# A two-layer mixture-of-experts kernel on one Trainium2 core: third pair's weights ahead, rows in quarters, a shorter first pair

## Chip, cores and metric

One core of a Trainium2 chip runs the whole program in one launch. The metric is the device time of that launch in microseconds (us), the median over runs. Engines are named as in the profile: PE is TensorE (PEld its weight loads), DVE is VectorE, ACT is ScalarE, POOL is GpSimd, and SP is SyncE, which issues most DMA transfers.

## The reference

The input is 256 tokens of width 1024. Two layers each run a mixer (a gated linear recurrence, latent attention and spatial gating side by side, then an output projection) and a mixture of experts; a third block with another attention follows. Only the mixture of experts is changed. All in float32:

```python
# N_GROUPS = 4, 8 experts per group, TOP_K = 2, D = 1024, D_EXPERT = 256
g_sel = top_1(g_logits + b_group)                  # one group of experts per token
e_local = top_2(e_logits[g_sel] + e_bias)          # two experts within it
weights = p_group * renormalised(p_expert)         # two gates per token
xi = x_pad[rows]                                   # the rows of one expert
h = silu(xi @ w1[e]) * (xi @ w3[e])                # w1, w3: 1024 x 256
out[rows] += (h @ w2[e]) * gate                    # w2: 256 x 1024
```

With 256 tokens and two experts for each there are 512 (token, expert) assignments over 32 experts.

## The kernel before

**Cells and pairs.** Each expert has a cell of 64 slots for its tokens. Two experts form a pair, which fills the 128 partitions; a layer walks 16 pairs (`PAIRS`), pair `q` using buffers of parity `par = q % 2`. A cell that overflows is handled behind the 16 pairs by code that is skipped when no cell does.

**Weights.** Six SBUF slots of 2 MB (`ring`) hold the weights. A pair takes three: `UP_LO` and `UP_HI` (the two halves, over the 1024 inputs, of `w1` and `w3` of both experts) and `DOWN` (`w2` of both). Even pairs use slots 2, 3, 4, odd pairs 5, 0, 1. SP runs `load_pair` in pair order: it waits until a slot's `freed` semaphore says that the last user is done, then issues four transfers for an upper slot or two for `DOWN`. The mixer's six input units and two halves of `w_out` pass through the same slots before the pairs do. `UP_LO` is freed by the first matmul of the second half of the up product, `UP_HI` by the transposes behind it, `DOWN` by the transposes behind the down product.

**Rows.** `x` is stored to DRAM as `x_store`. For each pair from 1 on, POOL's `fetch` issues one indirect DMA, which reads 128 rows of 4 KB at `rows_at` into `x_rows[par]`; slots without a token hold an index out of bounds. Pair 0 is gathered by matmuls with one-hot columns instead.

**One pair on PE** (`expert_pair`, L907 on): wait for `y_ready` (bank 5 read out); up product (L935, 32 matmul records, half of them for each upper slot) into bank 5; `gather(0)`, four transposes of the next pair's rows into bank 4 (L875); `combine(..., 0)`, which adds the pair before into the accumulators in banks 0 to 3 through one-hot matmuls on three bfloat16 parts (L886); two transposes of `hidden` (L952); `combine(..., 1)`; down product into banks 5 and 6 (L964); `gather(1)`, four more transposes. In pair 0 the combine works on zeros that POOL's memsets wrote.

**The other engines in a pair.** ACT: `silu` from bank 5 (L1687), then the first bfloat16 part of each half of the down result (L1694). DVE: the one-hot of the pair (`pair_hot`), `hidden`, `gain_half(0)` (the row gain applied to four gathered transposes, L2037), `turned` (a copy of the transposed hidden), then `split_rows`, the remaining parts of the result, with `gain_half(1)` between.

**Ahead of the pairs** DVE's `route` chooses experts and slots; PE's `by_slot` makes the tables, `gates_by_slot` runs inside the up product of pair 0. While this goes on SP has loaded pairs 0 and 1 into the ring.

Of the kernel before, what the change touches and what calls it, by code (L numbers as in the profile page):

```python
# [21 lines left out]
P = 128  # L22
# [18 lines left out]
NO_TOKEN = 256.0  # L41
FFN_AT = 11
# [5 lines left out]
          if h * M_DIM < 128 * (c + 1) and 128 * c < (h + 1) * M_DIM]  # L48
# [7 lines left out]
UNIT_COLS = [(0, 384), (384, 768), (1536, 1960), (1960, 2472), (1152, 1536), (768, 1152)]  # L56
UNIT_ORDER = (2, 3, 4, 5, 0, 1)
FIRST_ORDER = (2, 3, 0, 1, 4, 5)
# [9 lines left out]
                ("zeros", 2 * P), ("token", NT), ("row_limit", 1), ("piece", 6)]  # L68
# [69 lines left out]
def constant_table():  # L138
# [18 lines left out]
        "row_limit": np.where(p == 0, SEQ - 1.0, NO_TOKEN),  # L157
# [42 lines left out]
def program(nc, io, out, mixer=True, second=True):  # L200
    with ExitStack() as ctx:
# [51 lines left out]
        def nxt(*shape):  # L253
# [22 lines left out]
        counts_bf = nxt(P).bitcast(BF16).rearrange("p (a s) -> p a s", a=2)  # L276
        lane_work = nxt(NT, 2, NE)
# [3 lines left out]
        first_hot = xf[:, :, :, :].rearrange("p t k i -> p (t k i)")[:, 0:NT * P]\  # L281
            .rearrange("p (t e s) -> p t e s", t=NT, e=2)
# [5 lines left out]
        rows_at = nxt(PAIRS).bitcast(I32)  # L288
        over_rows_at = nxt(OVER_PAIRS).bitcast(I32)
# [14 lines left out]
        y_rest = nxt(2, HALF)  # L304
        biased = nxt(NT, NE)

# [48 lines left out]
        rope_work = place(square_at, 4, NT * A_HEADS, ROPE // 2)  # L355
        conv_w = nxt(2 * M_TILES, 5)
# [20 lines left out]
        second_end = at[0]  # L377
        at[0] = 0
# [38 lines left out]
        loaded_positions = sem("loaded_positions")  # L417
# [9 lines left out]
        gate_ln = sem("gate_ln")  # L427
        log_f_ready = sem("log_f_ready")
        gelu_ready = sem("gelu_ready")
# [4 lines left out]
        decay_done = sem("decay_done")  # L434
        conv_ready = sem("conv_ready")
        conv_act = sem("conv_act")
# [39 lines left out]
        for i, name in enumerate(SECOND_UNITS):  # L476
            used2[i % RING] += 1
            unit2[name] = (i % RING, used2[i % RING])
# [42 lines left out]
        LAYER_ROWS = [16 * (PAIRS // 2 - 1), 16 * (PAIRS // 2)]  # L521
# [6 lines left out]
        rows_known = sem("rows_known")  # L528
        stored = sem("stored")

        PAIR_SEMS = ("turn_done", "gathered", "xg_ready", "up_done", "silu_ready",
                     "hidden_ready", "turned_ready", "down_done", "high_ready", "y_ready", "low_ready", "vec")

        def pair_sems(tag):
# [16 lines left out]
        over_free = [{s: extra_freed[l][of_pair[s]] if s in DOWN else None for s in range(RING)}  # L551
                     for l in range(DEPTH)]
        OVER_BYTES = 160

        mixer_uses = [2 if s < 2 else 1 for s in range(RING)] if mixer else [0] * RING
        layer_uses = [b + PAIRS // 2 for b in mixer_uses]
        pair_bytes = [32 if s in DOWN else 64 for s in range(RING)]
        layer_lands = [16 * b + PAIRS // 2 * n for b, n in zip(mixer_uses, pair_bytes)]
# [11 lines left out]
        store_row = x_store.rearrange("(t p) d -> p t d", p=P)  # L570

# [4 lines left out]
        def _(sp):  # L576
# [4 lines left out]
            for half in range(2):  # L581
                c0, c1 = UNIT_COLS[2]
                sp.dma_start(unit_view(2, c1 - c0)[:, 4 * half:4 * half + 4, :],
                             io["w_in"][0, half * HALF:(half + 1) * HALF, c0:c1].rearrange("(k p) n -> p k n", p=P))\
                  .then_inc(loaded_half if half == 0 else landed[2], 16)
                if half == 0:
                    sp.dma_start(x[:, 1, :], io["x"][0, P:2 * P, :]).then_inc(loaded_x[1], 16)

            def load_pair(l, par, experts, lands, frees, used):

                for h, s in ((0, UP_LO[par]), (1, UP_HI[par])):

                    sp.wait_ge(frees[s], used(s))
                    for w, name in ((0, "w1"), (1, "w3")):
                        for i, e in enumerate(experts):
                            src = io[name][l, bass.ds(e, 1)].rearrange(
                                "o (p k) f -> p (o k f)", p=P)[:, h * 1024:(h + 1) * 1024]
                            sp.dma_start(up_view(s)[:, i, w].rearrange("p k f -> p (k f)"), src)\  # L598
                              .then_inc(lands[s], 16)
                s = DOWN[par]  # L600
                sp.wait_ge(frees[s], used(s))
                for i, e in enumerate(experts):
                    src = io["w2"][l, bass.ds(e, 1)].rearrange("o (p c) n -> p (o c n)", p=P)
                    sp.dma_start(down_view(s)[:, i].rearrange("p c n -> p (c n)"), src).then_inc(lands[s], 16)  # L604

# [31 lines left out]
            for l in range(DEPTH):  # L637
                if mixer:
                    order = UNIT_ORDER if l else FIRST_ORDER
# [17 lines left out]
                with sp.Fori(0, PAIRS // 2) as j:  # L657
                    for par in range(2):
                        load_pair(l, par, [4 * j + 2 * par, 4 * j + (2 * par + 1)], landed, freed,
                                  lambda s: j + (l * layer_uses[s] + mixer_uses[s] + 1))  # L660
# [3 lines left out]
                with sp.If(n_over > 0):  # L664
# [9 lines left out]
                    sp.wait_ge(extra_sums[l], OVER_PAIRS + 1)  # L674
# [54 lines left out]
        def _(pool):  # L729
# [6 lines left out]
            def rstd_of(dst, sums, n, signal):  # L736
# [8 lines left out]
                .then_inc(loaded_positions, 16)  # L745
# [9 lines left out]

            last_row = pool.to_reg(SEQ - 1)
# [6 lines left out]
            for l in range(DEPTH):  # L763
# [58 lines left out]
                pool.memset(y_words[:, 1, :], 0.0)  # L822
                step(pool.memset(onehot_words[:, 1, :], 0.0))
# [12 lines left out]

                def fetch(pair, at, land):

                    pool.indirect_dma_start(x_rows[:, pair % 2, :], None, x_store,  # L839
                                            bass.IndirectOffsetOnAxis(at[:, pair:pair + 1], 0),  # L840
                                            bounds_check=last_row, oob_is_err=False).then_inc(land, 16)

                pool.wait_ge(rows_stored, 32 * (l + 1))
                pool.wait_ge(rows_known, l + 1)
                for pair in range(1, PAIRS):
                    if pair >= 2:

                        pool.wait_ge(main["gathered"], 2 * (l * PAIRS + pair - 1))
# [3 lines left out]
                with pool.If(n_over > 0):  # L852
                    pool.wait_ge(main["gathered"], 2 * (l + 1) * PAIRS)
                    pool.wait_ge(extra_slots[l], OVER_PAIRS + 1)
                    for pair in range(OVER_PAIRS):
                        if pair >= 2:
                            pool.wait_ge(extra[l]["gathered"], 2 * (pair - 1))
                        fetch(pair, over_rows_at, extra_rows[l])
                        pool.wait_ge(extra_rows[l], 16 * (pair + 1))
# [10 lines left out]
        def _(pe):  # L870
            def gather(half, buf, S, dst, release=None):

                for i in range(4):
                    k = 4 * half + i
                    ins = pe.transpose(dst[:, i * P:(i + 1) * P],  # L875
                                       x_rows[:, buf, :].rearrange("p (i k) -> p k i", k=KD)[:, k, :], ident)
                    if release is not None and i == 0:

                        ins.then_inc(release, 1)
                ins.then_inc(S["gathered"], 1)  # L880

# [18 lines left out]
            def close_banks(l):  # L900

                q = (l + 1) * PAIRS - 1
                for t in range(NT):
                    for n in range(2):
# [4 lines left out]
                        if t == 0 and n == 0:  # L909

                            ins.then_inc(freed[DOWN[1]], 1)
                        else:
                            ins.then_inc(acc_done, 2 if t == 0 else 1)

            def expert_pair(par, q, S, land, free, lands, fetched, rows, more=True, within_up=None):

                ahead = par == 0 or more
# [1850 lines left out]
```

## Time and profile before

| | us |
|---|---|
| median of 3 runs | 1050.5 |
| lowest and highest run | 1049.88, 1054.56 |
| span of the profiled execution | 1051.5 |
| PE busy, share of the span | 1031.5, 98% |
| DVE, ACT, POOL busy | 397.2, 279.3, 97.9 |

The profile is of one execution; it records its span from the first to the last instruction, 1051.5 us, 1.0 us over the median of the runs, and no other time of its own. Times in rows are us from the start of that span. In a timeline row come start, length, engine, line, operation, tiles, shape and count, and in brackets idle time before it with what ended it.

### The profile page before, as it was taken

To read this page: it belongs to the slowest core of one execution; us is meant where nothing else is said; L and a number is where in the kernel's file an instruction comes from. 1 tells how busy PE (TensorE), PEld (TensorE's weight loads), DVE (VectorE), ACT (ScalarE), POOL (GpSimd) and SP (SyncE) were. 2 spreads that over 40 slices of the span, in tenths; PEclk is the share of its full clock that TensorE was granted. 3 is DMA by queue.
4 is the path that set the end of the run, shared out by engine and by line. 5 is a ranking of instruction groups with operands and counts; after the bars stand their busy time and mean duration, and the time that the engine had idled before them with its cause. 6 is when DMAs were issued, how large, how long until landed. Compare 5 with 4: busy or idle time off the path is not lost.

```text
span 1051.5 us, 12900 instructions
## 1 busy us (share of the span) xinstructions
PE 1031.5 (98%) x4599; PEld 535.9 (51%) x4599; DVE 397.2 (38%) x970; ACT 279.3 (27%) x540; POOL 97.9 (9%) x144
## 2 busy tenths in 40 slices
PE   8999999999999999999999999999999999999998
PEld 4787654333333434777654333333334756855443
DVE  2362343443344441452343444344431221445221
ACT  4355331111111113354341111111112004565200
POOL 1320221000000002210220000000000200000000
PEclk9999999999999999999999999999999999999999
DMA  8646258999999997245258999999979626842000
GB/s 294 223 147 253 80 200 307 411 411 413 412 411 411 414 368 241 74 176 225 81 201 324 412 411 413 413 411 412 414 300 368 253 29 148 324 161 80 0 1 40
DMA packets 95325, 280.44 MB, mean 267 GB/s; under 512 B 15957, under 2 KB 29699, under 8 KB 86960
## 3 DMA queue, kind: packets, MB, share of 16 engines
q1 hardware_dynamic: 90208, 273.27, 68.5%
q0 software_dynamic: 5072, 6.56, 1.8%
q8 instruction: 29, 0.48, 0.2%
q14 instruction: 16, 0.13, 0.0%
HBM read 286.99 MB, written 4.72 MB: 277 GB/s over the span
## 4 chain that ended last, share of the span: by engine, by line
PE 88%; SPq 7%; DMA 2%; ACT 1%; issue 1%; DVE 1%; DVEq 0%; ACTq 0%
PE bank L935 17%; PE bank L1523 11%; PE bank L964 9%; PE bank L1051 9%; PE bank L886 6%; SPq L598 5%; PE bank L1254 5%; PE bank L1066 4%; PE bank L875 3%; PE bank L1501 3%; PE bank L1672 3%; PE bank L1541 3%; PE bank L1657 3%; DMA ring<-in_w 2%; SPq L604 1%
## 5 line engine op out<-in xcount | busy, mean ns | idle before, releaser
L935 PE MATMUL bank<-ring,arena 128*64 128x512 f32 x1024 | 228.5, 596 | 1.5 <-DMA ring<-in_w 1.5
L935 PEld LDWEIGHTS bank<-ring,arena 128*64 128x64 f32 x1024 | 71.1, 137 | 132.8 <-issue 124.1
L964 PE MATMUL bank<-ring,arena 128*64 128x512 f32 x512 | 116.9, 598 | 0.0
L1523 PE MATMUL bank<-ring,xfT 128*128 128x512 f32 x256 | 113.4, 596 | 0.0
L1051 PE MATMUL bank<-ring,xfT 128*128 128x384 f32 (+2 forms) x256 | 96.1, 526 | 2.5 <-DMA ring<-in_w_in 2.5
L886 PE MATMUL bank<-arena 128*128 128x512 bf16 x384 | 93.3, 379 | 0.0
L1694 ACT ACTIVATE arena<-bank 128x512 bf16<-128x512 f32 (+1 forms) x64 | 38.2, 597 | 190.4 <-PE bank L964 190.4
L2025 DVE TENSOR_TENSOR arena<-bank,arena 128x512 f32<-128x512 f32 x60 | 41.5, 691 | 119.4 <-ACT arena L1694 119.4
L1523 PEld LDWEIGHTS bank<-ring,xfT 128*128 128x128 f32 x256 | 47.4, 190 | 55.5 <-issue 55.0
L964 PEld LDWEIGHTS bank<-ring,arena 128*64 128x64 f32 x512 | 33.9, 136 | 68.4 <-issue 68.4
L1051 PEld LDWEIGHTS bank<-ring,xfT 128*128 128x128 f32 x256 | 47.7, 192 | 40.0 <-issue 26.6
L1687 ACT ACTIVATE arena<-bank,arena 128x256 f32<-128x256 f32 x32 | 15.2, 475 | 198.6 <-PE bank L935 198.5
L839 POOL DMA_INDIRECT arena<-x_store,arena x30 | 30.7, 1024 | 370.8 <-PE bank L875 355.3
L2046 DVE SCALAR_TENSOR_TENSOR arena<-arena,bank 128x256 f32<-128x256 f32 x32 | 15.4, 480 | 113.2 <-ACT arena L1687 113.2
L1254 PE MATMUL bank<-ring,xfT 128*128 128x512 f32 x128 | 57.4, 596 | 0.0
L875 PEld LDWEIGHTS bank<-consts,arena 128*128 128x128 f32 x240 | 31.3, 195 | 48.7 <-issue 48.7
L886 PEld LDWEIGHTS bank<-arena 128*128 128x128 bf16 x384 | 37.8, 99 | 32.5 <-issue 1.6
L1066 PE MATMUL bank<-xfT,ring 128*128 128x256 f32 x192 | 43.0, 380 | 0.0
L875 PE MATMUL bank<-consts,arena 128*128 128x128 f32 x240 | 42.7, 300 | 0.0
L2037 DVE TENSOR_TENSOR arena<-bank,row_gain 128x512 f32<-128x512 f32 x60 | 41.2, 687 | 3.5
L1066 PEld LDWEIGHTS bank<-xfT,ring 128*128 128x128 f32 x192 | 36.2, 190 | 5.3
L2031 DVE TENSOR_TENSOR arena<-arena 128x512 bf16<-128x512 f32 x60 | 38.5, 682 | 0.0
(383 smaller groups left out, 1161.6 us busy)
## 6 DMA issues: line engine op xcount, KB each, us to landing
ring<-in_w SPq DMA_DIRECT2D x256, 512.0 KB
ring<-in_w SPq DMA_DIRECT2D x64, 1024.0 KB, 12.7
ring<-in_w_in SPq DMA_DIRECT2D x14, 2048.0 KB, 19.8
ring<-in_w_in SPq DMA_DIRECT2D x8, 1536.0 KB, 13.9
ring<-in_w_out SPq DMA_DIRECT2D x6, 2048.0 KB
x_store<-x POOLq DMA_DIRECT2D x4, 512.0 KB, 6.1
ring<-in_w_up_moba SPq DMA_DIRECT2D x1, 2048.0 KB
ring<-in_w_up_sb SPq DMA_DIRECT2D x1, 2048.0 KB
```

What stands on the lines that cost most here:

```text
L598: sp.dma_start(up_view(s)[:, i, w].rearrange("p k f -> p (k f)"), src)\
L875: ins = pe.transpose(dst[:, i * P:(i + 1) * P], x_rows[:, buf, :].rearrange("p (i k) -> p k i", k=KD)[:, k, :], ident)
L886: ins = pe.matmul(bank[2 * t + n][:, :], onehotT[:, par, t * P:(t + 1) * P], y_parts[:, par, i, n, :], start=False, stop=False, skip_group ...
L935: ins = pe.matmul(bank[5][CELL * e:CELL * (e + 1), :], xg[:, par, 4 * h + k, at:at + CELL], view[:, e, :, k, :], start=(h == 0 and k == 0) ...
L964: ins = pe.matmul(bank[5 + n][CELL * e:CELL * (e + 1), :], turned[:, par, c, CELL * e:CELL * (e + 1)], down_view(s)[:, e, c, n * HALF:(n + ...
L1051: ins = pe.matmul(dst[:, 0:w], xfT[:, k, t * P:(t + 1) * P], unit_view(u, w)[:, k, :], start=(k == 0), stop=(k == KD - 1))
L1066: ins = pe.matmul(dst[:, at:at + SEQ], unit_view(u, M_WIDTH)[:, k, c * P:(c + 1) * P], xfT[:, k, :], start=(k == 0), stop=(k == KD - 1))
L1254: ins = pe.matmul(bank[plan[name][0]][:, :], xfT[:, k, t * P:(t + 1) * P], unit_view(n, HALF)[:, k, :], start=(first and k == ks[0]), stop ...
L1523: ins = pe.matmul(dst[:, :], xfT[:, k, t * P:(t + 1) * P], w[:, k, :], start=(k == 0), stop=(k == KD - 1))
L2025: dve.tensor_tensor(y_rest[:, n, :], bank[5 + n][:, :], y_parts[:, par, 0, n, :], ALU.subtract)\
L2031: dve.tensor_tensor(y_parts[:, par, 2, n, :], y_rest[:, n, :], y_parts[:, par, 1, n, :], ALU.subtract).then_inc(S["low_ready"], 1)
L2037: dve.tensor_tensor(xg[:, par, 4 * half:4 * half + 4, :], src[:, :].rearrange("p (k s) -> p k s", k=4), row_gain_in[:, 4 * half:4 * half + ...
```

## The change

- **A third pair ahead.** The weights of pair 2 (`AHEAD`) no longer go through the ring. Twelve transfers of 512 KB bring them into twelve tiles of SBUF that the mixer no longer uses by then (`ahead_lo`, `ahead_hi`, `ahead_down`): `ahead_lo` and three of four `ahead_down` tiles while the mixer still runs, `ahead_hi` behind the router's logits, the last `ahead_down` tile behind the tables. The ring then holds pairs 0, 1, 3, 4, 5, ...: set (2, 3, 4) has pairs 0, 3, 5, 7, ..., 15 and set (5, 0, 1) has 1, 4, 6, ..., 14. SP's program is written out in a new order, and the mixer's units change slots (the first unit now has slot 5, `w_out` follows in the second and third unit's slots).
- **Rows in quarters.** From pair 2 on POOL issues four indirect DMAs per pair, one for each group of 32 slots; partition `32 * quarter + slot` receives 1 KB, one quarter of a row. DVE's one 32 x 32 block transpose of 1024 columns (`turn_fetched`) then gives `xg` directly, and ACT applies the row gain in eight activations (`gain_rows_turned`). PE's eight transposes per pair and DVE's two `gain_half` go. Pair 1 is still fetched whole and turned by PE, inside pair 0. The quarter indices come from one more matmul (`spread_rows`) and two DVE operations.
- **First pair.** Pair 0 has no combine, and POOL's two memsets go.
- **Banks.** The down product uses banks 4 and 6, so the up product (bank 5) no longer waits for it to be read. `UP_HI` is freed by the first combine matmul, `DOWN` by ACT when the down product is done.
- Some semaphores are merged; `first_hot` and the scratch of the squares move to other tiles.

```diff
+AHEAD = 2
+def ring_use(pair):
+    if pair < AHEAD: return pair, 0
+    return (pair - AHEAD - 1) % 2, (pair - AHEAD - 1) // 2 + 1
...
 # SP, per layer
-with sp.Fori(0, PAIRS // 2) as j:
-    for par in range(2):
-        load_pair(l, par, [4 * j + 2 * par, 4 * j + (2 * par + 1)], landed, freed, ...)
+use = first_use(0)
+load_up(l, 0, UP_LO[1], experts_of(1), landed, freed, use(UP_LO[1]))
+load_pair(l, 0, experts_of(0), landed, freed, use)
+full(sp, plan, "sc5")
+ahead_up(l, 0)
+sp.wait_ge(conv_ready, 2 * l + 2)
+ahead_down_tile(l, 0)
+sp.wait_ge(y_rows, 3 * l + 2)
+ahead_down_tile(l, 1)
+ahead_down_tile(l, 2)
+load_up(l, 1, UP_HI[1], experts_of(1), landed, freed, use(UP_HI[1]))
+load_down(l, DOWN[1], experts_of(1), landed, freed, use(DOWN[1]))
+full(sp, plan, "out3")
+sp.wait_ge(logits_done, 2 * l + 2)
+ahead_up(l, 1)
+use = first_use(1)
+load_up(l, 0, UP_LO[0], experts_of(3), landed, freed, use(UP_LO[0]))
+sp.wait_ge(tables_made, 3 * l + 3)
+ahead_down_tile(l, 3)
+load_up(l, 1, UP_HI[0], experts_of(3), landed, freed, use(UP_HI[0]))
+load_down(l, DOWN[0], experts_of(3), landed, freed, use(DOWN[0]))
+load_pair(l, 1, experts_of(4), landed, freed, use)
+with sp.Fori(0, (PAIRS - 6) // 2) as j:
+    for par in range(2):
+        load_pair(l, par, [4 * j + (10 + 2 * par), 4 * j + (11 + 2 * par)], landed, freed,
+                  lambda s: j + (l * layer_uses[s] + mixer_uses[s] + 3))
+load_pair(l, 0, experts_of(PAIRS - 1), landed, freed, first_use(PAIRS // 2 - 1))
...
 # POOL
+for g in range(P // SLOTS):
+    n = g * (at.shape[-1] // QUARTERS) + pair
+    w = D // QUARTERS
+    pool.indirect_dma_start(x_rows[:, pair % 2, g * w:(g + 1) * w], None, store_quarter,
+                            bass.IndirectOffsetOnAxis(at[:, n:n + 1], 0), ...).then_inc(land, 16)
...
 # PE, expert_pair
-    pe.wait_ge(S["y_ready"], 2 * q + 1)
...
-    if ahead:
-        pe.wait_ge(rows[1 - par], fetched)
-        gather(0, 1 - par, S, bank[4], free[UP_HI[par]])
-    pe.wait_ge(S["low_ready"], 2 * q + 1)
-    combine(1 - par, 0, None if ahead else free[UP_HI[par]])
+    if first:
+        pe.wait_ge(rows_landed[1], fetched)
+        gather_first(0)
+        gather_first(1)
+    else:
+        pe.wait_ge(S["low_ready"], 2 * q + 1)
+        combine(1 - par, 0, frees[1])
...
-    if ahead:
-        pe.wait_ge(S["xg_ready"], 2 * q + 3)
-        gather(1, 1 - par, S, bank[4], free[s])
...
 # ACT
+def gain_rows_turned(par, q, S, turns):
+    act.wait_ge(S["rows_turned"], turns)
+    for half in range(2):
+        for i in range(4):
+            k = 4 * half + i
+            ins = act.activation(xg[:, par, k, :], xg[:, par, k, :], ACT.Copy, scale=row_gain_in[:, k:k + 1])
+        ins.then_inc(S["xg_ready"], 1)
...
 # DVE, expert_pair
+def turn_fetched(par, S, land, count):
+    dve.wait_ge(land, count)
+    dve.transpose(xg[:, par, :, :].rearrange("p k (g i) -> p g k i", i=SLOTS),
+                  x_rows[:, par, :].rearrange("p (g r k) -> p g k r", g=P // SLOTS, k=KD))\
+       .then_inc(S["rows_turned"], 1)
...
     pair_hot(par, link, last_hot if last else onehotT[:, par, :])
+    if fetched is not None:
+        turn_fetched(1 - par, S, *fetched)
     dve.wait_ge(S["silu_ready"], q + 1)
```

## Rows read from the trace of the kernel before

**Rows 1.** The page, rate of all DMA in 40 slices of 26.3 us.
```profile
GB/s 294 223 147 253 80 200 307 411 411 413 412 411 411 414 368 241 74 176 225 81 201 324 412 411 413 413 411 412 414 300 368 253 29 148 324 161 80 0 1 40
```

**Rows 2.** Chain of waits: first pair of layer 0, closing matmuls of both layers.
```profile
157.68 5.30 PE bank L935 x24
...
392.87 3.63 PE bank L907 x8
...
787.14 3.63 PE bank L907 x8
```

**Rows 3.** Timeline of one middle pair of layer 1: PE, ACT and DVE.
```profile
601.90 0.71 PE L875 MATMUL bank<-consts,arena 128*128 128x128 f32 x4
602.02 0.47 ACT L1687 ACTIVATE arena<-bank,arena 128x256 f32<-128x256 f32 x1 [7.06 <-PE bank L935]
...
602.45 1.46 PE L886 MATMUL bank<-arena 128*128 128x512 bf16 x6
602.53 0.48 DVE L2046 SCALAR_TENSOR_TENSOR arena<-arena,bank 128x256 f32<-128x256 f32 x1 [4.01 <-ACT arena L1687]
...
603.98 1.46 PE L886 MATMUL bank<-arena 128*128 128x512 bf16 x6
...
605.37 3.65 PE L964 MATMUL bank<-ring,arena 128*64 128x512 f32 x16
...
608.95 0.71 PE L875 MATMUL bank<-consts,arena 128*128 128x128 f32 x4
...
609.59 7.09 PE L935 MATMUL bank<-ring,arena 128*64 128x512 f32 x32
...
613.34 0.18 DVE L2019 COPY arena<-arena 128x45 f32<-128x45 f32 x1
...
616.61 0.72 PE L875 MATMUL bank<-consts,arena 128*128 128x128 f32 x4
```

**Rows 4.** Timeline of pair 0 of layer 1, up to the start of pair 1.
```profile
550.05 5.37 PE L935 MATMUL bank<-ring,arena 128*64 128x512 f32 x24
...
557.79 0.71 PE L875 MATMUL bank<-consts,arena 128*128 128x128 f32 x4
...
558.80 0.68 DVE L2037 TENSOR_TENSOR arena<-bank,row_gain 128x512 f32<-128x512 f32 x1
...
565.48 7.09 PE L935 MATMUL bank<-ring,arena 128*64 128x512 f32 x32
```

**Rows 5.** DMA queues between 570 and 745 us, layer 1: packets, MB, share.
```profile
q1 hardware_dynamic: 16048, 70.28, 99.3%
q0 software_dynamic: 1727, 1.75, 2.9%
```

**Rows 6.** DMA queues between 175 and 340 us, layer 0: packets, MB, share.
```profile
q1 hardware_dynamic: 15131, 66.62, 100.1%
q0 software_dynamic: 1634, 1.12, 2.2%
```

**Rows 7.** Timeline: PE starting the last pair's second up half, layer 1.
```profile
776.93 3.65 PE L935 MATMUL bank<-ring,arena 128*64 128x512 f32 x16 [0.19 <-DMA ring<-in_w]
```

**Rows 8.** Waits of PE between 150 and 400 us, the longest: total, times, longest.
```profile
PE bank L1008 <- issue: 2.6, 1, 2.6
```

**Rows 9.** Stretch at pair 0's start, layer 1: engines, clock, DMA share, GB/s.
```profile
548.00:552.00 4.00, 4.00 (x34) 2.68 (x31) 2.77 (x15) 2.39 (x9) 2.00 (x2) 1.00 0.40 157
```

**Rows 10.** Timeline of SP at layer 1's start: loads of pair 2 issued.
```profile
554.75 5.50 SPq L598 DMA_DIRECT2D ring<-in_w  x8
```

**Rows 11.** POOL's fetches: length in ns (min/median/max), and time to landing.
```profile
L839 POOL DMA_INDIRECT arena<-x_store,arena x30: 987/1030/1169, 157.9 to 742.3; - x30
...
DMA to landing us min/median/max: 3.2/7.0/8.4
```

**Rows 12.** Timeline of ACT: four gain activations for pair 0, layer 1.
```profile
548.00 1.15 ACT L1919 ACTIVATE arena<-bank,row_gain 128x128 f32<-128x128 f32 x4 [3.15 <-PE bank L1400]
```

**Rows 13.** Stretch after the idle gap behind layer 0: engines, clock (0.50), DMA.
```profile
401.00:402.00 1.00, 1.00 (x5) 0.87 (x4) 0.84 (x2) 1.00 (x5) 0.00 (x0) 0.50 0.03 2
```

More of the change, by code:

```diff
@@ L870, in _ @@
         def _(pe):
[L871 to L880, printed above, removed]
             def combine(par, n, release=None):
@@ new lines, in _ @@
+                with pe.Fori(1, (PAIRS - AHEAD) // 2) as j:
+                    for rp in range(2):
+                        expert_pair(1 - rp, 2 * j + (q0 + 1 + rp), main, ring_pair(rp), ring_lands(rp, j),
+                                    ring_frees(rp))
+                pe.wait_ge(over_ready, l + 1)
+                n_over = pe.value_load(overint[0:1, l, CELLS_OVER:CELLS_OVER + 1], min_val=0, max_val=2)
+                expert_pair(1, q0 + PAIRS - 1, main, ring_pair(0), ring_lands(0, last), ring_frees(0))
@@ L1683, in _, with expert_pair @@
             step = Chain(act, act_step)
[L1685 removed]
+            def gain_rows_turned(par, q, S, turns):
+                act.wait_ge(S["rows_turned"], turns)
+                for half in range(2):
+                    for i in range(4):
+                        k = 4 * half + i
+                        ins = act.activation(xg[:, par, k, :], xg[:, par, k, :], ACT.Copy, scale=row_gain_in[:, k:k + 1])
+                    ins.then_inc(S["xg_ready"], 1)
+            def expert_pair(par, q, S, turns, free, last=False):
                 act.wait_ge(S["up_done"], q + 1)
@@ L1693, in expert_pair @@
                     act.wait_ge(S["down_done"], 2 * q + (n + 1))
-                    act.activation(y_rest[:, n, :] if last else y_parts[:, par, 0, n, :], bank[5 + n][:, :], ACT.Copy)\
+                    if n == 1 and free is not None:
+                        act.nop().then_inc(free, 1)
+                    act.activation(y_rest[:, n, :] if last else y_parts[:, par, 0, n, :], bank[DOWN_BANKS[n]][:, :],
+                                   ACT.Copy)\
                        .then_inc(S["high_ready"], 1)
@@ L2048, in expert_pair @@
                    .then_inc(S["hidden_ready"], 1)
-                if ahead:
-                    gain_half(0, q + 1, S, bank[4], 1 - par)
+                if first is not None:
+                    gain_first(0, first)
                 dve.wait_ge(S["turn_done"], q + 1)
@@ L2053, in expert_pair @@
                    .then_inc(S["turned_ready"], 1)
-                if ahead:
+                if first is not None:
+                    gain_first(1, first)
+                if not last:
                     split_rows(par, q, S, link)
```

394 lines of the change are left out of this document (236 added, 158 removed).

## The prediction

> **What bounds the kernel now.** I read the rates by slice first: while the pairs run, DMA moves 411 to 414 GB/s in slice after slice, and in the mixers long slices lie at 74 to 253 [rows 1]. The chain then gives a layer's expert part its length: 157.68 to 392.87, 235.2 us in layer 0 [rows 2]; 550.05 to 787.14, 237.1 us in layer 1 [rows 2, 4]. The timeline of one middle pair shows PE with no gap: from one first transpose (601.90) to the next (616.61) are 14.71 us [rows 3], and sixteen of them are 235.4. So PE sets the pace. DMA is just as long, though. A pair is eight transfers of 512 KB and two of 1 MB, 6.29 MB; the hardware queue moved 70.28 MB in 175 us [rows 5], 401.6 GB/s or 15.67 us a pair, and 66.62 MB in 165 us [rows 6], 15.58 us a pair. DMA is slower than PE by 0.9 us a pair, starts two pairs ahead, and is overtaken just at the end: the last pair of layer 1 waited for its upper slot (776.93, ended by DMA) [rows 7], while in layer 0 the longest wait of PE from 150 to 400 us is one behind the pairs [rows 8]. The reader should keep both clocks: whatever PE gains per pair, DMA must be able to follow.
>
> **The change on PE.** In the row of one pair the pieces are: four transposes 601.90 to 602.45 (0.55), combine and hidden transposes to 603.98 (1.53), second combine to 605.37 (1.39), down to 608.95 (3.58), four transposes to 609.59 (0.64), up to 616.61 (7.02) [rows 3]. The change takes 0.55 + 0.64 = 1.19 out: a pair becomes 13.52. Nothing new steps in, by these covers. `hidden` needs silu (0.47, begun 0.12 after the up product) and DVE (0.48): it is ready 1.11 us after the up product [rows 3], and the first combine, about 1.3 of the 1.53, covers it by 0.2; without that cover the rest is 1.1 us a pair. The block transpose is in no row. DVE passes 512 columns in 0.68 [rows 4], so 1024 in about 1.4; taken as 32 separate blocks at the 0.18 of a small copy [rows 3] it would be 5.8; a free one would be 0. It is nearest to the elementwise row, so I take 1.4. It fits: DVE is through with a pair's remains and one-hot at 613.52, silu would end 0.59 after the up product, at 617.2 [rows 3], so 3.7 us stand open. At 5.8 a pair grows by 2.1 to 15.6, still no longer than DMA's. Behind its wait for landed rows stand `hidden` on DVE and then PE; but a fetch is issued right behind the transpose two pairs before: four issues at 1.03 and 8.4 to land, serially some 13 us [rows 11], against a period of 27. ACT's eight gains cost 2 x 1.15 = 2.3 [rows 12] between silu and the first down eviction, which comes 0.2 + 1.4 + half of 3.6, some 4.7 us, behind the up product: hidden.
>
> **First pair.** Before: 550.05 to 565.48, 15.43 us [rows 4]. Now the combine's 2.6 go, but DVE becomes late: its hidden product ends about where the first gain starts (558.80), the gain takes 0.68 [rows 4], the copy of the transposed hidden at most 0.48 (the same size as the hidden product [rows 3]), so the down product starts near 560.05 and ends 3.58 later: 13.6 us. `spread_rows` and the index operations add one short matmul, 0.25 at most, ahead of pair 0. PE therefore starts pair 3 at 0.25 + 13.6 + 2 x 13.52 = 40.9 us after the old start of pair 0, where it was 15.43 + 2 x 14.71 = 44.9.
>
> **The change on DMA.** The 6.29 MB of pair 2 move into the mixer, where the queue has room [rows 1]. In layer 1 the old queue ran dry 0.40 of the way through 548 to 552, at about 549.6 [rows 9], and the first ring refill was issued at 554.75, 4.7 us after the start of pair 0 [rows 10]. Now `ahead_hi` (2.1 MB, 5.2 us) fills just this gap to about 554.8. Then pairs 3 and 4 load without a break, 2 x 15.7, to about 586. Pair 5 needs the slots of pair 3, and PE frees the first of them 4.7 us into pair 3: at 550.05 + 40.9 + 4.7 = 595.7. **DMA stands idle for some 9 us**, since pair 2 gives no ring slot back. SP's new waits cost nothing beside this: the one for the tables comes before the slot that is queued behind it is free. Slot changes of the mixer's units I cost at nothing, since they are loaded in slices with room; each one late would cost 5 us (2 MB).
>
> So against before, where pair 2's first load was issued at 4.7, pair 5's is issued at 45.6 instead of 4.7 + 3 x 15.6 (3 x 15.58 to 3 x 15.67, 46.7 to 47.0): DMA's end comes 5.9 us earlier in each layer. Two corrections. From issue at 554.75 through 13.67 pairs at 15.67 the last upper slot should have landed at 769.0, and it was 776.9 [rows 7, 10]: 8 us of start and lag. If part of that grows with the pairs moved, three pairs fewer give up to 1.75 back; if it is paid at every start, nothing: I take 0.9. And the fetches: twelve fetches made 1727 packets, 144 each [rows 5, 11], so a slot without a token costs a packet too. Between the two windows 0.63 MB more rows took 81.2 - 58.1 = 23 engine-us more (2.9% of 16 engines for 175 us, 2.2% for 165), 0.15 us per 4 KB row; the rest, 17 us over some 1300, is 13 ns per empty packet [rows 5, 6]. Four fetches are 432 packets more a pair: 5.6 us over 16 engines, 0.35 us a pair. The low bound is nothing: the queue as a whole moved 411 to 414 GB/s with more rows and with fewer [rows 1]. The high bound is the mean software packet, 47 ns: 1.27 us. Most added packets are empty, so I take 0.2, times ten pairs: 2.0 us. A layer gains 5.9 + 0.9 - 2.0 = 4.8.
>
> PE would reach the last pair's second half at 40.9 + 12 x 13.52 + 3.5 = 206.6 us after its start, DMA delivers it at 226.9 - 4.8 = 222.1: from about pair 10 on PE waits for DMA, some 2 us a pair, and the 10.2 us from that half to the closing matmuls stay as they were. Layer 0 had no wait to speak of at its end and the same crossing, so the same 4.8. The sum: 1051.5 - 9.6 = 1041.9 of span, and 1.0 less on the median: **1041**.
>
> Against the change stands the clock. In the gap behind layer 0, after 2.6 us of idle PE [rows 8], the granted clock was 0.50, the 1.2 GHz level [rows 13]. The new waits are shorter, and a slow spell inside a pair that waits anyway costs nothing; only behind the last wait it would. The Trainium skill, "TensorE: Matmul & The Clock Gate", "HAM oscillation", tells of kernels where waits for DMA between short bursts drop the clock each time; by it the last 10 us of each layer would be at risk. I add nothing to the sum for it.
>
> The rates themselves are worth a second look. Both windows show over 400 GB/s on the hardware queue alone [rows 5, 6], and the sum goes by that. The Trainium skill, "DMA: Bandwidth & Descriptors", "Specifications", puts the HBM limit of a core near 358 GB/s; by it a pair would take 17.6 us and DMA would bound even the old kernel; the trace disagrees.
>
> **Rivals.**
> - *DMA's time moves with the whole pair* (no idle at pair 5, or made good): 15.6 us a layer, 1050.5 - 31 = 1019. For it: room in the mixer [rows 1]. Against: the ring's order, worked out above. 0.09.
> - *PE stays the bound.* 0.25 + 13.6 + 15 x 13.52 = 216.7 a layer against 235.2 and 237.1 saves 39: 1012. It needs DMA at 14 us a pair, which no window shows. 0.04.
> - *Eaten up.* Packets or a slower transpose cost 0.4 to 0.6 a pair instead of 0.2: 1046 to 1055. 0.17.
> - *Slower: empty packets at the full price.* The place is the 16 DMA engines during pairs 6 to 15. At 47 ns a packet the period grows by 1.27, ten pairs lose 12.7 and the layer ends 12.7 - 5.9 = 6.8 later: 1064. It decides from 0.59 us a pair on. Against it: 13 ns from the two windows. 0.12.
> - *Forecast:* 1032 to 1046, 0.58.
>
> **Numbers.** A change of 0.5% (5 us) is about what a measurement of this kernel can tell from none. Faster by that, below 1045.2: nearly all of the forecast and the first two rivals, 0.68; within: the third and a rest of the forecast, 0.20; slower 0.12. The range 1026 to 1054 leaves out the second rival, most of the first and most of the slower one. The likeliest case's own range is 1032 to 1046.
>
> **What would show it.** A middle pair early in a layer at 13.5 us, without L875; pair 0 near 13.6; DMA rate falling near 37 to 45 us after pair 0's start, then the plateau; SP issuing pair 5 at about 45.6; waits of PE on `ring<-in_w` growing to some 2 us a pair from pair 10 on; about 576 software packets a pair, and a hardware rate not below 395 GB/s. It is wrong if there is no dip, if PE waits for ACT or DVE (silu, rows turned), or if the hardware rate falls below 385.

## The result, and the profile after

The changed kernel took 1048.5 us in the median of 20 runs (1045.4 to 1051.5), beside 1050.7 for the kernel before in 20 runs. The ratio is 0.9974, 95% interval 0.9964 to 0.9984: faster by 2.7 us by this ratio, where 9.5 were forecast. Its profiled execution took 1048.0 us and has a span of 1046.1. The middle of the prediction, the pairs and the queue, can be read back row by row; most of the loss is at the edges.

A middle pair, layer 1 (timeline of PE, DVE and ACT; [rows 3] are its counterpart):

```profile
599.49 7.04 PE L1030 MATMUL bank<-ring,arena 128*64 128x512 f32 x32
...
603.40 2.04 DVE L2153 STREAM_TRANSPOSE arena<-arena 128x1024 f32<-128x1024 f32 x1
...
606.46 1.47 PE L967 MATMUL bank<-arena 128*128 128x512 bf16 x6
...
606.95 2.44 ACT L1790 ACTIVATE arena<-arena,row_gain 128x128 f32<-128x128 f32 x8
...
607.77 0.39 PE L1048 MATMUL bank<-consts,arena 128*128 128x128 f32 x2
...
607.99 1.46 PE L967 MATMUL bank<-arena 128*128 128x512 bf16 x6
...
609.38 3.65 PE L1062 MATMUL bank<-ring,arena 128*64 128x512 f32 x16
...
612.87 1.03 PE L1030 MATMUL bank<-ring,arena 128*64 128x512 f32 x4
```

From 599.49 to 612.87 are 13.38 us, without the eight transposes and without a wait. VectorE's turn (2.04) ends at 605.44, before the up product does; ScalarE's eight gains (2.44) lie beside the two combines and end (609.39) as the down product begins.

The first pair of layer 1, PE and ACT together ([rows 4] before):

```profile
544.50 5.37 PE L1030 MATMUL bank<-ring,arena 128*64 128x512 f32 x24
...
552.23 1.16 PE L1013 MATMUL bank<-consts,arena 128*128 128x128 f32 x8
...
554.80 0.51 PE L1048 MATMUL bank<-consts,arena 128*128 128x128 f32 x2 [1.41 <-DVE arena L2171]
...
559.33 7.07 PE L1030 MATMUL bank<-ring,arena 128*64 128x512 f32 x32
```

```profile
552.38 1.28 ACT L1795 ACT_TABLE_LOAD   x1 [6.12 <-PE bank L1030]
553.68 0.47 ACT L1795 ACTIVATE arena<-bank,arena 128x256 f32<-128x256 f32 x1
```

It is 14.83 us long. TensorE waits 1.41 for the hidden product and, ahead of the down product, another 0.56. ScalarE loads the table for silu only when the up product is done. In the kernel before the same load lay beside the up product, whose last matmuls ran from 555.95 to 557.8:

```profile
556.58 1.28 ACT L1687 ACT_TABLE_LOAD   x1 [5.17 <-DVEq L2526]
```

In layer 0 the clock fell as well behind the two waits (the second row is a window: engines, granted clock 0.57, DMA share, GB/s). The down product took 5.35 us, not 3.65, and the pair 16.53:

```profile
168.19 5.35 PE L1062 MATMUL bank<-ring,arena 128*64 128x512 f32 x16 [0.56 <-DVE arena L2177]
```

```profile
168.00:172.00 4.00, 3.81 (x10) 1.44 (x12) 0.68 (x2) 0.14 (x1) 2.29 (x3) 0.57 0.99 353
```

The queue's idle stretch in front of pair 5 is there, in layer 0 at 200 to 208 us (the last two columns are DMA's share and GB/s); in layer 1 SP issued pair 5 at 590.80, 46.3 us after pair 0's start:

```profile
192.00:200.00 8.00, 8.00 (x40) 2.90 (x38) 2.38 (x5) 3.40 (x10) 4.00 (x4) 1.00 0.75 304
200.00:208.00 8.00, 8.00 (x39) 2.62 (x36) 5.50 (x9) 1.39 (x4) 1.45 (x2) 1.00 0.24 79
```

```profile
590.80 5.13 SPq L625 DMA_DIRECT2D ring<-in_w  x8
```

Late in layer 1, the second up halves of PE that waited for DMA:

```profile
689.00 3.65 PE L1030 MATMUL bank<-ring,arena 128*64 128x512 f32 x16 [1.45 <-DMA ring<-in_w]
...
705.08 3.65 PE L1030 MATMUL bank<-ring,arena 128*64 128x512 f32 x16 [1.38 <-DMA ring<-in_w]
...
721.17 3.65 PE L1030 MATMUL bank<-ring,arena 128*64 128x512 f32 x16 [1.44 <-DMA ring<-in_w]
...
737.25 3.65 PE L1030 MATMUL bank<-ring,arena 128*64 128x512 f32 x16 [1.40 <-DMA ring<-in_w]
...
752.46 3.65 PE L1030 MATMUL bank<-ring,arena 128*64 128x512 f32 x16 [1.44 <-DMA ring<-in_w]
...
767.60 2.80 PE L1030 MATMUL bank<-ring,arena 128*64 128x512 f32 x12 [0.64 <-DMA ring<-in_w]
```

DMA sets the pace: 16.08, 16.09, 16.08 us a pair, and 15.2 for the last two, beside which no fetch runs. The last of these halves begins 223.1 us after pair 0; 222.1 was forecast. The hardware queue (with [rows 5, 6]: packets, MB, share) from 210 to 365 us moved 396 GB/s, and the software queue some 190 packets a pair:

```profile
q1 hardware_dynamic: 14067, 61.43, 99.8%
q0 software_dynamic: 1920, 1.06, 2.5%
```

Behind the pairs of layer 1 the closing matmuls and the first transposes of the last block:

```profile
777.74 3.76 PE L988 MATMUL bank<-arena 128*128 128x512 f32 x8
785.09 2.75 PE L1107 MATMUL bank<-consts,x 128*128 128x128 f32 x16 [3.59 <-issue]
```

From the one to the other are 7.35 us, where the kernel before took 4.78 (787.07 to 791.85, with 1.08 of issue). So the pairs of layer 1 became 3.9 us shorter (233.2 from 237.1) and those of layer 0 1.2 (234.0 from 235.2), and 2.6 went again behind them. Behind layer 0 it went the other way: the same stretch took 3.60 us, where it was 6.30 before.

The clock fell behind this gap as well (window as above, granted clock 0.71). The sixteen transposes took 2.75 us, not 1.97, and from their start to the end of the span are 261.0 us, where the kernel before took 259.6:

```profile
785.00:787.60 2.60, 2.51 (x16) 2.51 (x17) 0.58 (x1) 1.82 (x8) 0.00 (x0) 0.71 1.05 380
```

It does not always fall there: in e3 below, with a gap of 3.52 us, the transposes took 1.97, and from their start to the end were 259.6 us.

### The profile page after: what moved, and what is told of

It is laid out like the page before. It is cut to its first block, busy times and chain, and to the rows that moved or that the text cites. A ratio compares the mean times of both kernels' runs of the same rounds, so it can differ in the third digit from the quotient of the medians.

```text
span 1046.1 us, 12424 instructions
## 1 busy us (share of the span) xinstructions
PE 996.5 (95%) x4355; PEld 506.8 (48%) x4355; DVE 416.5 (40%) x948; ACT 329.5 (32%) x752; POOL 178.4 (17%) x224
## 4 chain that ended last, share of the span: by engine, by line
PE 71%; SPq 20%; DMA 4%; issue 2%; ACT 2%; DVE 1%; DVEq 0%; ACTq 0%
SPq L625 16%; PE bank L1622 11%; PE bank L1030 10%; PE bank L1150 9%; PE bank L1062 5%; PE bank L1353 5%; PE bank L1165 4%; SPq L633 4%; PE bank L967 3%; DMA ring<-in_w 3%; PE bank L1600 3%; PE bank L1771 3%; PE bank L1640 3%; PE bank L1756 3%; PE bank L1499 1%
## 5 line engine op out<-in xcount | busy, mean ns | idle before, releaser
L1030 PE MATMUL bank<-ring,arena 128*64 128x512 f32 x960 | 215.9, 595 | 26.9 <-DMA ring<-in_w 26.9
L928 POOL DMA_INDIRECT arena<-x_store,arena x112 | 112.1, 1001 | 249.8 <-DVE arena L2153 217.8
L1030 PEld LDWEIGHTS bank<-ring,arena 128*64 128x64 f32 x960 | 68.9, 137 | 167.4 <-issue 163.6
L1062 PE MATMUL bank<-ring,arena 128*64 128x512 f32 x480 | 111.3, 606 | 1.1 <-DVE arena L2177 1.1
L967 PE MATMUL bank<-arena 128*128 128x512 bf16 x360 | 87.8, 380 | 0.0
L1795 ACT ACTIVATE arena<-bank,arena 128x256 f32<-128x256 f32 x32 | 15.2, 474 | 218.2 <-PE bank L1030 218.1
L1622 PEld LDWEIGHTS bank<-ring,xfT 128*128 128x128 f32 x256 | 47.9, 192 | 55.8 <-issue 55.3
L1790 ACT ACTIVATE arena<-arena,row_gain 128x128 f32<-128x128 f32 x224 | 68.1, 389 | 2.3 <-DVE arena L2153 2.3
L1150 PEld LDWEIGHTS bank<-ring,xfT 128*128 128x128 f32 x256 | 47.1, 190 | 38.1 <-issue 23.0
L1062 PEld LDWEIGHTS bank<-ring,arena 128*64 128x64 f32 x480 | 32.7, 138 | 65.5 <-issue 65.5
L967 PEld LDWEIGHTS bank<-arena 128*128 128x128 bf16 x360 | 33.0, 98 | 53.0 <-issue 24.3
L2153 DVE STREAM_TRANSPOSE arena<-arena 128x1024 f32<-128x1024 f32 x28 | 56.9, 2034 | 3.2
L1353 PEld LDWEIGHTS bank<-ring,xfT 128*128 128x128 f32 x128 | 23.4, 190 | 25.3 <-issue 24.9
```

The lines of the kernel that those rows point to most:

```text
L928: pool.indirect_dma_start(x_rows[:, pair % 2, g * w:(g + 1) * w], None, store_quarter, bass.IndirectOffsetOnAxis(at[:, n:n + 1], 0), bound ...
L967: ins = pe.matmul(bank[2 * t + n][:, :], onehotT[:, par, t * P:(t + 1) * P], y_parts[:, par, i, n, :], start=False, stop=False, skip_group ...
L1030: ins = pe.matmul(bank[5][CELL * e:CELL * (e + 1), :], xg[:, par, 4 * h + k, at:at + CELL], ups[h](e, k), start=(h == 0 and k == 0), stop= ...
L1062: ins = pe.matmul(bank[DOWN_BANKS[n]][CELL * e:CELL * (e + 1), :], turned[:, par, c, CELL * e:CELL * (e + 1)], down(e, c, n), start=(c == ...
L1150: ins = pe.matmul(dst[:, 0:w], xfT[:, k, t * P:(t + 1) * P], unit_view(u, w)[:, k, :], start=(k == 0), stop=(k == KD - 1))
L1353: ins = pe.matmul(bank[plan[name][0]][:, :], xfT[:, k, t * P:(t + 1) * P], unit_view(n, HALF)[:, k, :], start=(first and k == ks[0]), stop ...
```

## The experiments

All ratios are to the kernel before, run beside each kernel on the same chip.

| kernel | median us | ratio (95%) |
|---|---|---|
| changed kernel | 1048.5 | 0.9974 (0.9964 to 0.9984) |
| e1 before, again | 1051.2 | 0.9998 (0.9986 to 1.0010) |
| e2 one quarter fetched | 1040.3 | 0.9884 (0.9866 to 0.9901) |
| e3 first pair filled | 1047.9 | 0.9971 (0.9959 to 0.9983) |
| e4 no prefetch | 1061.9 | 1.0103 (1.0087 to 1.0119) |
| e5 whole rows fetched | 1042.4 | 0.9925 (0.9911 to 0.9939) |
| e6 empty fetches | 1038.7 | 0.9879 (0.9864 to 0.9894) |
| e7 whole rows, turns on PE | 1052.4 | 1.0011 (1.0001 to 1.0020) |
| e8 three sets | 1033.9 | 0.9830 (0.9817 to 0.9843) |
| e9 last block's units held | 1047.2 | 0.9962 (0.9948 to 0.9976) |
| e10 three sets, filled | 1032.8 | 0.9825 (0.9811 to 0.9839) |
| e11 three sets, filled, held | 1030.5 | 0.9801 (0.9787 to 0.9814) |
| e12 table loaded early | 1045.0 | 0.9944 (0.9931 to 0.9958) |
| e13 three sets, early, held | 1031.3 | 0.9813 (0.9800 to 0.9827) |

**The baseline.** No edit.

> The kernel before, unchanged, timed beside itself. Theory A, the baseline was read wrongly: in every run of the changed kernel the time is 1.8 to 1.9 us longer than the span, so the span of 1051.5 on which the sum was built belongs to a run of about 1053.4, 2.7 over the median; then the runs here have times about 1.9 over their spans, spans near 1048.8, and another profiled execution shows a shorter expert part or a shorter gap behind it than 235.2 and 237.1 us. Theory B, as the prediction took it: the span lies about 1 us over the time, spans near 1051.7 with a median of 1050.6, and the profile repeats 235.2 and 237.1. Ratio 1.000 by both.

Theory A, as far as time and span go. This profile's run took 1052.0 us over a span of 1049.7, so a run is some 2 us longer than its span, and the 1051.5 of the first profile belongs to a run of about 1053.5, not to one of 1050.5. The forecast difference (-9.6 in span, -9.5 in time) does not hang on it, since both ends moved. The pairs repeated 237.0 us in layer 1; in layer 0 they took 236.8, longer than the 235.2 and not shorter. What was shorter is the stretch behind layer 0, 5.27 us and not 6.30.

**The two halves of the change.** First the prefetch is taken out:

```
-ahead_up(l, 0) ... ahead_down_tile(l, 3)
+with sp.Fori(0, (PAIRS - 2) // 2) as j:
+    for par in range(2):
+        load_pair(l, par, [4 * j + (4 + 2 * par), 4 * j + (5 + 2 * par)], landed, freed, ...)
```

> The changed kernel without the prefetch: pair 2 loads into the ring as before, with the quartered fetches, the transpose on VectorE and the first pair without its combine left in. Theory A, the prefetch gives what the prediction worked out, 5.9 to 6.8 us of DMA's time a layer, and DMA sets the end: the dip behind pair 4 is gone, the last upper half lands some 6 to 9 us later in each layer, time 1060 to 1066. Theory B, the prefetch gives nothing, since the queue stands idle for what it saved: 1047 to 1051. Theory C, PE sets the pace: 1048.5 plus nothing, and no wait of PE for DMA.

Theory A, 1061.9. The prefetch is worth 1.0103 - 0.9974 of 1050.9, 13.5 us; the prediction's terms for it (5.9 and 0.9 a layer) make 13.6. The rest of the change, alone, makes the kernel 10.8 us slower. The counterpart, the prefetch without relief for TensorE, was made by fetching whole rows (always those of pair 1) and standing in eight transposes of a constant a pair:

```
+def turn_ident():
+    for i in range(4):
+        pe.transpose(bank[7][:, (2 + i % 2) * P:(3 + i % 2) * P], ident, ident)
```

> As the one with whole rows, and TensorE turns a constant eight times in each pair but the first, as much work as the transposes that the change took from it: a stand-in for the prefetch alone, with the transposes left on TensorE. Theory A, without TensorE's 1.2 us a pair the prefetch has nothing to give: a pair takes 14.6, the layer ends at TensorE's pace with few waits for DMA, 1046 to 1050. Theory B, DMA sets the end whatever TensorE does: as the one with whole rows, about 1040.

Theory A, 1052.4, a little over the range: no wait of TensorE for DMA in either layer (its longest, over both layers, was that of 1.4 in the first pair). As built here, neither half gains anything alone; the prefetch gives DMA the time, and the shorter pair lets TensorE use it.

**The fetches.** One of four fetches a pair:

```
-ROWS_LAND = 16 * QUARTERS
+ROWS_LAND = 16
-for g in range(P // SLOTS):
+for g in range(1):
```

> The changed kernel with one of the four fetches of each pair; three quarters of each row are left as they were. Theory A, the packets of the fetches take time from the weights' queue: a pair takes 16.1 us where four fetches run beside it and 15.2 at the layer's end where none do, so with one of four about 15.4; 10.7 pairs behind pair 5's issue give some 7 us a layer, time 1034 to 1038. The prediction's own price (0.2 us a pair for the added packets): some 2.8 a layer, about 1043. Theory B, the longer period comes from PE's waits or from the ring and not from packets: period stays at 16.1, time 1046 to 1050.

1040.3, and 15.5 us a waiting pair: the fetches do take time from the weights; the size lies between the two figures of theory A and the prediction's price. Then number against bytes: one fetch of whole rows (`fetch_whole(pair)` in the loop), and four that move almost nothing (`last_quarter = pool.to_reg(0)`).

> The changed kernel with one fetch of whole 4 KB rows for each pair in place of four fetches of 1 KB quarters (always the rows of pair 1, so about as many bytes as before; what VectorE turns is then not the pair's rows). Theory A, what costs is the number of fetches: as with one quarter, 1039 to 1042, and a waiting pair takes 15.5 to 15.7 us as in the kernel before. Theory B, what costs is the bytes or rows that land: no gain over four quarters, 1046 to 1050, a waiting pair 16.1.

> The changed kernel with its four fetches a pair issued, but with a bound that leaves out nearly every row, so that they move almost nothing (the rows keep older contents). Theory A, the number of fetches costs: 1046 to 1050, a waiting pair still about 16 us. Theory B, the bytes or rows cost: 1036 to 1039, a waiting pair near 15.2. The prediction's price for slots without a token, 13 ns each, would add some 0.1 us a pair to the changed kernel: about 1050.

Waiting halves with whole rows:

```profile
317.66 3.65 PE L1030 MATMUL bank<-ring,arena 128*64 128x512 f32 x16 [1.44 <-DMA ring<-in_w]
...
333.55 3.65 PE L1030 MATMUL bank<-ring,arena 128*64 128x512 f32 x16 [1.46 <-DMA ring<-in_w]
...
349.44 3.65 PE L1030 MATMUL bank<-ring,arena 128*64 128x512 f32 x16 [1.44 <-DMA ring<-in_w]
```

and with empty fetches:

```profile
314.50 3.65 PE L1030 MATMUL bank<-ring,arena 128*64 128x512 f32 x16 [1.48 <-DMA ring<-in_w]
...
330.01 3.65 PE L1030 MATMUL bank<-ring,arena 128*64 128x512 f32 x16 [1.46 <-DMA ring<-in_w]
...
345.52 3.65 PE L1030 MATMUL bank<-ring,arena 128*64 128x512 f32 x16 [1.44 <-DMA ring<-in_w]
```

A pair takes 15.89 with whole rows, 15.51 with empty fetches, 16.1 with quarters; e5 lies just over both figures of its theory A. So what costs most is rows that land, and pieces of 1 KB cost more than whole rows: 0.57 us a pair for 0.13 MB (0.40 MB in three pairs) against 0.38 for 0.19 MB (0.57 in three). The 0.38 takes one fetch without rows to cost as much as four, which no run shows; if it cost nothing, whole rows would take 0.69 (from 15.2), so per byte the pieces cost 1.2 to 2.1 times as much. Theory A of e6 fell: four fetches without rows make the kernel 10.0 us faster than four with rows. They are not free, though: 15.51 is 0.3 over the 15.2 of the last two pairs.

**The queue's idle time.** The twelve tiles are used again, so that weights go round through three sets:

```
-with sp.Fori(0, (PAIRS - 6) // 2) as j: ...
+for pair in range(5, PAIRS):
+    if pair % 3 == AHEAD:
+        ahead_up(l, 0, pair)
+        ahead_up(l, 1, pair)
+        sp.wait_ge(ahead_freed, 3 * (l * AHEAD_USES + pair // 3) + AHEAD_BASE)
+        for n in range(4):
+            ahead_down_tile(l, n, pair)
+    else:
+        load_pair(l, pair % 3, experts_of(pair), landed, freed, first_use(pair // 3))
```

> The changed kernel with the twelve ahead tiles used again by pairs 5, 8, 11 and 14: the weights go round through three sets of tiles and not two, and nothing else is changed. Theory A, the queue's idle time in front of pair 5 (some 8 to 9 us a layer) is lost for good because pair 2 gives back no slot: without it the last upper half lands some 205 to 212 us after the layer's first pair begins and not at 223, TensorE at 13.4 us a pair could be there at 205.7, time 1018 to 1030, waits for DMA only in the last pairs. Theory B, the idle time costs nothing or the queue gives it back elsewhere: 1045 to 1050. Beside it: the gap of TensorE behind layer 1 (3.5 to 3.8 us in all kernels with the change, 1.1 before), if it comes from a queue that is full at that moment, shrinks only where the queue is not full there.

1033.9: 15.1 us under the changed kernel. The same windows as above no longer dip:

```profile
192.00:200.00 8.00, 8.00 (x40) 3.03 (x40) 2.43 (x5) 4.00 (x11) 3.57 (x4) 1.00 1.02 404
200.00:208.00 8.00, 8.00 (x40) 2.96 (x37) 5.33 (x9) 2.25 (x8) 2.51 (x3) 1.00 1.03 408
```

In layer 0 the last upper half is there 215.5 us after pair 0 (372.60 from 157.05) and not at 223.9. Some 0.9 of these 8.4 us belong to the slow first pair of that profile: with the first pair filled (e3, below) the half is there at 223.0. The other 7.5 or so are the idle time, which was lost for good. The range for theory A was too low, since DMA at 16.1 a pair still ends behind TensorE (waits of 0.8 to 1.5 from pair 11 on); the gap behind layer 1 stayed at 3.4.

**The first pair.** Matmuls on zeros in its waits:

```
 gather_first(1)
+add_zeros(6)
...
+if first:
+    add_zeros(3)
```

> The changed kernel with matmuls on zeros in the first pair's two waits (six before the hidden transposes, three behind them; they add nothing to the sums). Theory A, the wait of TensorE in the first pair lets its clock fall, as it did in layer 0 (granted 0.57, the down product 5.35 us where it took 3.65 in layer 1): filled, the first pair takes 14.8 us in both layers and the time falls by 1 to 2 us, to about 1047. Theory B, the clock fell there by chance or for another reason: layer 0's first pair stays at 16.5 or varies, and the time stays within 1 us of 1048.5. By the prediction's 13.6 us for the first pair the fillers would only delay it, by about 1 us a layer, 1049 to 1050.

1047.9: by time not told apart from the changed kernel. In the trace both down products took 3.65. Over all profiles the product of the first pair ran slow (5.15 to 5.35) in 13 of 16 layers with the waits and in none of 10 where these were filled or shortened. Then the cause of the wait:

```
 act.activation(expout[:, :, 0:7], expin[:, :, 0:7], ACT.Exp).then_inc(kept_or_exp, 1)
+step(act.activation(silu[:, 0, 0:1], ident[:, 0:1], ACT.Silu))
```

> The changed kernel, in which ScalarE applies silu once to one column of a constant, right behind the router's exponentials and ahead of the first pair's up product. Theory A, what the prediction left out of the first pair is ScalarE's table load for silu (1.28 us), which with the change begins only when the up product is done: loaded early, the first pair takes 13.5 to 13.6 us in both layers as predicted, the two waits of TensorE shrink from 2.0 to under 0.8 us, the clock has less cause to fall, pair 5 is issued 1.3 to 3 us earlier and the time falls by 2.5 to 4 us, to about 1045. Theory B, something else makes the hidden product late: the first pair stays at 14.8 to 16.5, 1048 to 1049.

Theory A, 1045.0. Layer 1, ACT and PE:

```profile
545.79 1.28 ACT L2037 ACT_TABLE_LOAD   x1
547.09 0.20 ACT L2037 ACTIVATE arena<-consts 128x1 f32<-128x1 f32 x1
551.95 0.47 ACT L1795 ACTIVATE arena<-bank,arena 128x256 f32<-128x256 f32 x1 [4.66 <-PE bank L1030]
```

```profile
544.02 5.37 PE L1030 MATMUL bank<-ring,arena 128*64 128x512 f32 x24
...
554.14 3.65 PE L1062 MATMUL bank<-ring,arena 128*64 128x512 f32 x16 [0.56 <-DVE arena L2178]
557.59 4.92 PE L1030 MATMUL bank<-ring,arena 128*64 128x512 f32 x22
```

The first pair is 13.57 us long in both layers (171.88 from 158.31, 557.59 from 544.02), and the ratio falls from 0.9974 to 0.9944, 3.2 us.

**Behind layer 1.** Later units of the last block wait for the closing matmuls:

```
 for name in SECOND_UNITS[0:RING]:
+    if name == SECOND_UNITS[1]:
+        sp.wait_ge(acc_done, 4 * DEPTH)
     columns(name)
```

> The changed kernel, in which the second and later weight units of the last block are issued only when the closing matmuls of layer 1 are done, so that the queue is not full while TensorE passes from the pairs to the last block. Theory A, the gap of TensorE there (3.5 to 3.8 us in seven profiles with the change, 1.1 before) is a code packet that stands behind weights in a full queue: the packet lands some 2 us behind the start of the closing matmuls and not 4.5, the first transposes come 4.8 us behind it and not 7.3, and the time falls by about 2.5 us, to 1046. Theory B, the gap comes from the longer program and not from the queue: it stays at 7.3, time 1048 to 1049; later, TensorE could wait for a unit that comes late.

The expectation gave the gap too narrowly (2.1 to 3.8 us in the eight profiles so far). In the changed kernel two packets that the profile calls instruction began between 782 and 784 us, 4.6 and 4.7 behind the closing matmuls' start, in a full queue; the larger one ended at 5.9 (packets, MB, share):

```profile
q1 hardware_dynamic: 365, 0.74, 99.8%
q8 instruction: 1, 0.02, 3.8%
q14 instruction: 1, 0.01, 1.1%
```

With the units held, the queue is empty, the larger packet begins 2.0 us behind that start and ends at 3.0, and the transposes follow after 4.5 us and not 7.35:

```profile
781.23 3.76 PE L990 MATMUL bank<-arena 128*128 128x512 f32 x8
785.72 1.97 PE L1109 MATMUL bank<-consts,x 128*128 128x128 f32 x16 [0.74 <-issue]
```

In all 15 profiles the first transposes behind layer 1 began 1.4 to 1.6 us after this packet had ended, whether it ended 3.0 (e9), 4.3 (e5) or 5.9 us (changed kernel) behind the closing matmuls' start. The time alone (0.9962 against 0.9974) does not tell the two apart. On top of three sets it does just so:

> Three sets, and matmuls on zeros in the first pair's two waits. Theory A, these waits let TensorE's clock fall, and without them the down product of the first pair takes 3.65 us in both layers (5.15 to 5.35 in ten of the twelve first pairs without fillers so far); what TensorE gains there DMA takes back in part at the layer's end: 1030 to 1033. Theory B, the fall has another cause: some first pairs show 5.2 again, 1033 to 1035.

> Three sets, the first pair's waits filled, and the third and later units of the last block held back until the closing matmuls of layer 1 are done. If the gap behind layer 1 comes from the full queue, another 2.5 us below the one without the hold, 1028 to 1031; if not, the same as that one within 1 us.

The fillers' 0.5 us is within the intervals, with both down products at 3.65. The hold gave 0.9825 to 0.9801, 2.5 us, as expected; 1030.5 us is the best of all. At last the early table in place of the fillers:

> Three sets, the early use of silu in place of the fillers, and the held units of the last block. Theory A, the three losses stand beside one another: against three sets alone (1033.9) the hold gives the 2.3 us that it gave with fillers and the early table up to 1.3 to 3 a layer, as far as DMA does not take it back at the layer's end, 1026 to 1030. Theory B, DMA's end sets the pace from about pair 10 on and takes back all that the first pair gains: as three sets with fillers and hold, 1030 to 1031.

Theory B: 1031.3, not told apart from e11. Once DMA is busy without a break it sets each layer's end, and what the first pair gains is waited away.

## Why the prediction missed

**The prefetch: right.** 13.6 forecast, 13.5 measured, with its parts: the queue filled in the mixer, pair 5 issued at 46.3 (45.6 forecast), the idle stretch, PE waiting for DMA late in each layer, some 2.3 us a pair (0.9 and 1.4; forecast 2).

**The middle pair: right.** 13.38 against 13.52, the first combine covering `hidden`. The turn took 2.04 and not the 1.4 taken, inside its 3.7 us of room.

**The step that failed: the first pair.** "Its hidden product ends about where the first gain starts (558.80)" carried a moment over from a kernel in which ScalarE's table load lay beside the up product. It has no row in the prediction, and it stood behind the up product now: 14.83 in layer 1, not 13.6. In layer 0 the clock came on top. "I add nothing to the sum" for the clock rested on the view that only a slow spell behind the last wait costs anything; but the first pair releases the slots on which pairs 3 to 5 hang. With the table early, the pairs of the two layers took 232.1 and 231.4 us, 463.5 together; the prediction's 230.4 and 232.3 (4.8 off each) make 462.7. Loading the table early gave 3.2 us (1.4 to 4.9 by the two intervals), which is what the step cost.

The Trainium skill, "ScalarE: Activation LUTs", "What ACT_TABLE_LOAD costs", gives a load as about 1283 ns, whatever the set; the rows agree (1.28). The Trainium skill, "TensorE: Matmul & The Clock Gate", "HAM oscillation", which the prediction weighed, tells of waits for DMA between short bursts that drop the clock each time. The trace disagrees for the usual waits on weights: from 684 to 740 us, with two of them (0.9 and 1.4) in every pair, the granted clock was 1.00. It agrees where one of them was longer, 2.12 us in e12 (the row below; granted clock 0.68 from 670 to 674 us) and 2.34 in e2: the half behind it took 5.35 and not 3.65. Behind the first pair's waits, which are for VectorE, the clock fell in 13 of 16 layers.

```profile
670.38 5.35 PE L1030 MATMUL bank<-ring,arena 128*64 128x512 f32 x16 [2.12 <-DMA ring<-in_w]
```

**What no step named: the code behind layer 1.** The prediction let the work behind the closing matmuls stand as it was. Now the queue is still full behind layer 1, where in the kernel before it ran dry at about 788 us, and the packet that TensorE's next code is taken to need begins 2.7 us later (4.7 against 2.0). Held units gave 1.3 (not told apart) and 2.5 us. Behind layer 0 the same stretch became shorter, which no step named either.

**The fetches: size near, reason wrong, the sum in part by luck.** In layer 1 the late pairs beside which fetches run took 16.08 us, 0.41 over the 15.67 that the sum was built on, and not 0.2; but the last two, beside which none runs, took 15.2. From pair 5's issue to the last upper half these make 176.8 us, where 176.5 were forecast (222.1 - 45.6). And the price was worked out for slots without a token; it lies mostly on the rows that land, and more on pieces of 1 KB than on whole rows. There are 190 packets a pair, not 576. The 10.8 us that the rest of the change costs without the prefetch do not measure this term, since the first pair's loss, the one behind layer 1 and more pairs with fetches are in them.

So 6.8 us were missed. By the timed edits 3.2 of them belong to the first pair and 1.3 to 2.5 to the work behind layer 1; no run times the rest. The spans say where it lies, 1046.1 against the 1049.7 of e1: the pairs of both layers became 6.6 us shorter (467.3 from 473.8) and not 9.6; the stretch behind layer 0 became 1.7 shorter (3.60 from 5.27), the one behind layer 1 2.6 longer, what follows it, where the clock fell, 1.4 longer, and the mixer of layer 1 0.6 longer. Of the rivals, *eaten up* gave the right range of times (1046 to 1055); its 0.4 a pair came true where fetches run, but most of the time went by other losses than the one that it named. *DMA's time moves with the whole pair* became true in part with three sets, at 1034 and not 1019. *Slower: empty packets* fell with e6.

Open: why the compiled program puts the table load ahead of the wait for the up product in one kernel and behind it in the other. In the kernel before, ScalarE walks the pairs in a loop from pair 0 on, two a round, and the trace has 14 of these loads; in the changed kernel the first pairs are written out ahead of the loop, and there are two, one a layer. That this is the reason is likely, but no run tries it. Open too is whether the packet is TensorE's code, which is inferred from the times alone, and why the stretch behind layer 0 became shorter.

## What to carry to other kernels

A buffer used once ahead of a ring moves transfers forward, but it gives no slot back, and the queue stands idle later for what it saved: let it rotate with the ring. When work is taken from the front of a stage, look for what lay beside it, table loads too, since that is the new path. And where a change makes DMA the last to finish, look at what else needs the queue at that moment, code among it.

## What the hardware showed unexpectedly

Rows gathered in pieces of 1 KB cost the weights' queue 1.2 to 2.1 times per byte what rows of 4 KB did (0.57 us for 0.13 MB, 0.38 to 0.69 for 0.19 MB), while slots without a row cost little. VectorE's block transpose of 128 x 1024 took 2.04 us, three times the 0.68 of an elementwise pass over 512 columns. TensorE's clock fell after waits of 1.41 and 0.56 us with a short matmul between them in 13 of 16 layers, did not fall at the usual waits for weights of 0.9 and 1.4 us, which stand 5 us apart, and fell behind two such waits of 2.12 and 2.34 us.
